# Common batches for two units in the chunked RWKV-7 recurrence

**Profile.** One profiled execution on the slowest core, in us unless ns is written; L12 is line 12 of the kernel. 1 busy time (PEld: TensorE's weight loads), 2 busy tenths in 40 slices (PEclk: granted clock), 3 DMA queues, 4 the chain that ended last, 5 costly groups with the idle time before them and its releaser, 6 DMA issues. The chain is left out here.

```text
span 1195.1 us, 44338 instructions; the slowest of 8 cores (1175.1 to 1195.1 us)
## 1 busy us (share of the span) xinstructions
PE 1091.1 (91%) x20178; PEld 925.0 (77%) x20178; DVE 484.0 (41%) x1176; ACT 482.4 (40%) x976; POOL 234.4 (20%) x210
## 2 busy tenths in 40 slices
PE   5499988879999999999899999899999998899997
PEld 3399975677777777777777777777777897899997
DVE  0701006335546546546445545546544432211003
ACT  4421115345445545545445445455444423131004
POOL 0611210022223232232222222222222200000000
PEclk9599999999999999999999999999998898899999
DMA  7051220040101001001001001000004302999930
GB/s 234 1 185 71 71 98 36 1 132 17 44 3 59 4 3 60 3 4 59 3 4 43 20 3 48 15 3 25 3 3 152 138 4 79 337 346 349 342 150 19
DMA packets 15538, 94.75 MB, mean 79 GB/s; under 512 B 3036, under 2 KB 6888, under 8 KB 8440
## 3 DMA queue, kind: packets, MB, share of 16 engines
q1 hardware_dynamic: 15352, 91.91, 22.6%
HBM read 90.00 MB, written 1.90 MB: 77 GB/s over the span
## 5 line engine op out<-in xcount | busy, mean ns | idle before, releaser
L106 PE MATMUL psum<-h_high,rwkv_w_high_k 128*128 128x384 f32 (+1 forms) x192 | 79.5, 414 | 7.8 <-DVE rwkv_w_low_k L968 5.5
L1047 DVE TENSOR_TENSOR rwkv_Gs<-psum,cst_sb 128x192 f32<-128x192 f32 (+1 forms) x120 | 41.5, 346 | 86.8 <-PE psum L1269 86.1
L106 PE MATMUL psum<-h_high,rwkv_w_high_v 128*128 128x384 f32 (+1 forms) x192 | 76.4, 398 | 0.0
L1269 PEld LDWEIGHTS psum<-rwkv_X,x 32*32 32x32 f32 x4352 | 47.0, 106 | 35.4 <-DVE rwkv_X L1061 28.1
L1269 PE MATMUL psum<-rwkv_X,x 32*32 32x32 f32 x4352 | 57.9, 195 | 17.3 <-DVE rwkv_X L1061 17.2
L751 POOL TENSOR_TENSOR rwkv_pp<-rwkv_cs,rwkv_sg 128x384 f32<-128x384 f32 x16 | 16.0, 1000 | 277.3 <-DVE rwkv_cs L997 277.3
L1269 PEld LDWEIGHTS psum<-rwkv_Gs,rwkv_XQ 32*32 32x32 f32 x4352 | 47.7, 107 | 26.1 <-issue 15.9
L1269 PE MATMUL psum<-rwkv_Gs,rwkv_XQ 32*32 32x32 f32 x4352 | 59.0, 196 | 6.8 <-DVE rwkv_Gs L1047 3.5
L106 PEld LDWEIGHTS psum<-h_high,rwkv_w_high_k 128*128 128x128 f32 x192 | 37.1, 193 | 35.1 <-issue 30.4
L107 PE MATMUL psum<-h_low,rwkv_w_high_k 128*128 128x384 f32 (+1 forms) x192 | 62.6, 326 | 1.2 <-issue 1.2
L108 PE MATMUL psum<-h_high,rwkv_w_low_k 128*128 128x384 f32 (+1 forms) x192 | 62.2, 324 | 1.0 <-issue 1.0
(11 more groups left out here) (310 smaller groups left out, 2622.8 us busy)
## 6 DMA issues: line engine op xcount, KB each, us to landing
end_ring<-in_w_ff SPq DMA_DIRECT2D x14, 2048.0 KB, 34.4
panel_raw<-in_panels SPq DMA_DIRECT2D x10, 1024.0 KB, 6.3
x<-in_w_kv SPq DMA_DIRECT2D x8, 1024.0 KB, 5.2
gate_tiles<-in_w_gates SPq DMA_DIRECT2D x4, 2048.0 KB, 19.3
x<-in_xT SPq DMA_DIRECT2D x4, 1028.0 KB, 15.2
x<-in_w_r SPq DMA_DIRECT2D x8, 512.0 KB, 5.9
end_ring<-in_w_out SPq DMA_DIRECT2D x2, 2048.0 KB, 23.5
x<-in_w_ff SPq DMA_DIRECT2D x2, 2048.0 KB, 36.5
```

Source lines behind the costliest of these rows:

```text
L106: nc.tensor.matmul(out, w_hi, x_hi, start=k == 0, stop=False)
L1047: vec_i.done((f"g{i}", n), nc.vector.tensor_tensor(nc_of(Gs, n), nc_of(YQ, n), over(level[:, i, :], n), ALU.mult))
L1269: last = nc.tensor.matmul(out[r, c, :], stationary(r, c, g % 2), moving(r, c), start=True, stop=True)
```

**Starting point.**

- time, median of 3 runs (lowest to highest): 1199.92 us (1195.77 to 1202.66)
- the profiled execution: time; span of its slowest core: 1197.02 us; 1195.1 us
- spans of the eight cores: 1175.1 to 1195.1 us
- granted TensorE clock of the cores: 0.956 to 0.971 of full speed
- busy: TensorE products; weight loads: 1091.1 us (91%); 925.0 us (77%)
- busy: VectorE; ScalarE; GpSimd: 484.0 us (41%); 482.4 us (40%); 234.4 us (20%)

**Task.**

```python
def wkv_scan(r, w, k, v, a, b, s0):
    """S_t = S_{t-1} diag(w_t) + (S_{t-1} a_t) b_t^T + v_t k_t^T ; y_t = S_t r_t."""
    ...

def rwkv_branch(z, z_prev, wkv0, shift_mu, decay_w0, decay_w2, aaa_a0, aaa_a2, gate_g2,
                k_k, k_a, r_k, lnx_w, lnx_b):
    ...
    logw = -jax.nn.softplus(-(decay_w0 + jnp.tanh(xw) @ decay_w2)) - 0.5
    decay = jnp.exp(-jnp.exp(logw.astype(jnp.float32)))
    a = jax.nn.sigmoid(aaa_a0 + xa @ aaa_a2)
    g = jax.nn.sigmoid(xg) @ gate_g2
    ...
    y, s_T = wkv_scan(r_h, w_h, k_h, v_h, -kk, kk * a_h.astype(jnp.float32), wkv0)
    mu = jnp.mean(y, axis=-1, keepdims=True)
    var = jnp.mean(jnp.square(y - mu), axis=-1, keepdims=True)
    y = ((y - mu) * lax.rsqrt(var + LNX_EPS)).reshape(N, T, RWKV_WIDTH)
    y = y * lnx_w.astype(jnp.float32) + lnx_b.astype(jnp.float32)
    ...
```

**Change tried.** Two lists, `EVEN` and `ODD`, replace `SLOT`. Two units, 12 or 11 chunks, form a group, whose matrices are inverted in common batches of up to 12 chunks over an even and an odd slot (slots 2d and 2d + 1 for units 2d and 2d + 1), and whose folding and hops take the two slots after it; the normalization follows in the next even slot. The loop over slots ends at UNITS + 2 instead of UNITS. Fill steps stand two together, in many places with a hop between them. The tiles of the inverse hold two units (`GC` = 12 chunks), Y and W each get a PSUM bank, folding gets two banks. The rate product no longer goes into the side bank after its readers: it is issued right after decay, from the other 64 rows, into bank 0 or 2. The first block of the trunk's weights is loaded late in the recurrence instead of at its start, and six working tiles take its place in memory. The part of the output that comes from the values is folded with the additions and added by VectorE. The core of the diff:

```diff
+GC = 2 * UC
...
-SLOT = ["weights", "decay", ("fill", 0), "grams", "squares",
-        ("fill", 1), "matrix", "zed",
-        ("fill", 2), "zed_out", ("y", 0), "rate",
-        ("fill", 3), "x0", "emm", "sums", ("y", 1),
-        ("fill", 4), "emm_out", "centre", "key_rate", "enn", ("w", 1), "enn_out",
-        ("fill", 5), ("y", 2), "hop",
-        ("fill", 6), "ksum", "keys", ("w", 2),
-        ("fill", 7), "var", "norms", ("y", 3), "hop",
-        ("fill", 8), "evac_k", "turned_keys", "decays", ("w", 3),
-        ("fill", 9), "keys_out", ("products", "k"), ("y", 4), "hop",
-        ("fill", 10), ("w", 4), "turned",
-        ("fill", 11), "key_rates", "cut_k", "removal", "turned_out", "bonus", "last_y", "hop",
-        ("fill", 12), ("products", "b"), "low_k", "spread", "akv",
-        ("fill", 13), "akv_out", "gate", "receptance", "last_t", "hop",
-        ("fill", 14), "hop",
-        ("fill", 15), "evac_r", "evac_v", "output", "cut_v"]
+EVEN = ["decay", ("fill", 0), ("fill", 1), "squares", "zed", "zed_out",
+        ("fill", 2), "centre", ("fill", 3), ("grams", 0), ("matrix", 0), "rate", "sums",
+        ("fill", 4), ("fill", 5), "emm", "ksum", "emm_out", "key_rate",
+        ("fill", 6), "var", ("fill", 7), ("grams", 1), "enn", ("matrix", 1), "enn_out", "keys", "norms",
+        ("fill", 8), "evac_k", ("fill", 9), ("y", 0), "turned", "x0", "turned_out", "decays", "keys_out",
+        ("fill", 10), "hop", ("fill", 11), ("y", 1), ("turned_keys", 0), ("keys_back", 0), "removal",
+        ("fill", 12), "hop", ("fill", 13), ("w", 1), ("turned_keys", 1), ("products", "k"), ("keys_back", 1), "key_rates", "bonus", "cut_k", "gate",
+        ("fill", 14), "hop", ("fill", 15), ("y", 2), ("products", "b"), "low_k", "receptance",
+        "evac_r", "evac_v", "cut_v"]
+ODD = ["decay", ("fill", 0), "hop", ("fill", 1), ("w", 2), "squares", "rate",
+       ("fill", 2), "hop", ("fill", 3), ("y", 3), "values", "values_out", "sums",
+       ("fill", 4), "hop", ("fill", 5), ("w", 3), ("output", 0), "key_rate",
+       ("fill", 6), "hop", ("fill", 7), ("y", 4), "akv", "ksum", "keys", "akv_out", "norms",
+       ("fill", 8), "evac_k", "hop", ("fill", 9), ("w", 4), "decays", "spread",
+       ("fill", 10), "hop", ("fill", 11), "last_y", "removal", ("products", "k"),
+       ("fill", 12), "hop", ("fill", 13), "last_t", "key_rates", "bonus", "cut_k", "low_k",
+       ("fill", 14), "hop", ("fill", 15), ("products", "b"), "receptance",
+       "hop", ("output", 1), "evac_r", "evac_v", "cut_v"]
...
+        GA, KB, AT, SV = matrix_at, sb("KB", GC, 2, C), sb("AT", GC, C), sb("SV", GC, 2, C)
...
+        XI = sb("XI", GC, C)
...
+        Gs, X, XQ, across = sb("Gs", GC, Q), sb("X", GC, Q), sb("XQ", GC, Q), sb("across", GC, Q)
...
+        members = lambda d: (2 * d, 2 * d + 1)
...
+        group = lambda u: u // 2
...
+        at = lambda t, u: t[:, first(u):first(u) + chunks_of(u)]
...
-        YQ, WQ = (bank(2)[:, i * UC * Q:(i + 1) * UC * Q].rearrange("p (c t) -> p c t", c=UC) for i in range(2))
...
-        FOLD, FOWN = bank(3)[:, 0:UW].rearrange("p (c t) -> p c t", c=UC), bank(3)[:, TAILP:TAILP + OT]
...
-        HOP = bank(4)[:, UW:UW + HD]
...
-        N = bank(4)[:, 0:UW].rearrange("p (c t) -> p c t", c=UC)
...
+        YQ, WQ = (bank(i)[:, 0:GC * Q].rearrange("p (c t) -> p c t", c=GC) for i in (2, 4))
...
+        FOLD, FOWN = [bank(i)[:, 0:UW].rearrange("p (c t) -> p c t", c=UC) for i in (3, 4)], [bank(i)[:, TAILP:TAILP + OT] for i in (3, 4)]
...
+        HOP = bank(3)[:, 0:HD]
...
+        rates = lambda v: bank(0 if v % 2 else 2)
...
-            for s in range(-QUNITS, UNITS + 1):
-                hop = 0
-                for step in SLOT:
-                    if step == "hop":
-                        if "hop" in steps and valid(s) and hop < chunks_of(s):
-                            steps["hop"](s, hop)
+            hop = 0
+            for s in HALVES:
+                if s % 2 == 0:
+                    hop = 0
+                for step in (ODD if s % 2 else EVEN):
+                    name, i = step if isinstance(step, tuple) else (step, None)
+                    if name == "hop":
+                        u, c = 2 * (s // 2) - 2 + hop // UC, hop % UC
+                        if "hop" in steps and valid(u) and c < chunks_of(u):
+                            steps["hop"](u, c)
                         hop += 1
-                        continue
-                    name, i = step if isinstance(step, tuple) else (step, None)
-                    if name in steps:
+                    elif name in steps:
...
+                        pool_p.wait(sp, ("b1", UNITS - 2))
+                        vec_p.wait(sp, ("a", UNITS - 2))
+                        act_p.wait(sp, ("pi", UNITS - 2))
+                        for dst, src, loaded in prefetch:
+                            sp.dma_start(dst, src).then_inc(loaded, 16)
...
-                def rate(v):
-                    side_free(("rate", v))
-                    pe_p.done(("rate", v), nc.tensor.matmul(wide(side, v), lora_w[half[1], pair(v), :], lora_low[half[1], first_col(v):first_col(v) + width(v)], start=True, stop=True))
+                    if v % 2 and valid_group(group(v) - 1):
+                        act_i.wait(pe, ("kb", v - 2))
+                    elif valid_group(group(v) - 2):
+                        act_i.wait(pe, ("last_t", group(v) - 2))
+                        vec_i.wait(pe, ("last_t", group(v) - 2))
+                    pe_p.done(("rate", v), nc.tensor.matmul(wide(rates(v), v), lora_w[half[1], pair(v), :], lora_low[half[1], first_col(v):first_col(v) + width(v)], start=True, stop=True))
...
+                def turned(d):
+                    pe_i.wait(act, ("at", d))
+                    if valid_group(d - 1):
+                        pe_f.wait(act, ("m", d - 1))
+                    for n in members(d):
+                        last = nc.scalar.activation(at(AT, n), nc_of(G[n % 2], n), ACT.Copy)
+                    act_i.done(("at", d), last)
...
+                def level_x(d, i):
+                    pe_i.wait(vec, (f"w{i}", d))
+                    vec_i.done((f"x{i}", d), nc.vector.tensor_tensor(gr(X, d), gr(WQ, d), gr(X, d), ALU.add))
+                    transposed(d, i)
...
+                def level_y(d, i):
                     if i == 0:
 
-                        vec_i.wait(pe, ("ga", n))
-                        after(pe, act_i, "last_t", n - 1)
-                        after(pe, vec_i, "last_t", n - 1)
+                        vec_i.wait(pe, masked(2 * d + 1))
+                        if valid(2 * d + 2):
+                            act_p.wait(pe, ("sig_a", 2 * d + 2))
+                        if d:
+                            act_i.wait(pe, ("last_y", d - 1))
+                            vec_i.wait(pe, ("last_y", d - 1))
                     else:
-                        vec_i.wait(pe, (f"x{i - 1}", n))
-                    pe_i.done((f"y{i}", n), each(n, YQ, lambda r, c, a: GA[r, r.start // HD, c, Q * a:Q * a + Q], lambda r, c: X[r, c, :] if i else ident4[r, :]))
-
-                def level_w(n, i):
-                    vec_i.wait(pe, (f"g{i}", n))
-                    vec_i.wait(pe, (f"xq{i - 1}", n))
-                    pe_i.done((f"w{i}", n), each(n, WQ, lambda r, c, a: XQ[r, c, :], lambda r, c: Gs[r, c, :]))
-
-                def last_y(n):
-
-                    vec_i.wait(pe, (f"x{LEVELS - 1}", n))
-                    for c in range(chunks_of(n)):
+                        vec_i.wait(pe, (f"x{i - 1}", d))
+                    pe_i.done((f"y{i}", d), each(d, YQ, lambda r, c, a: GA[r, r.start // HD, c, Q * a:Q * a + Q], lambda r, c: X[r, c, :] if i else ident4[r, :]))
+
+                def level_w(d, i):
+                    vec_i.wait(pe, (f"g{i}", d))
+                    vec_i.wait(pe, (f"xq{i - 1}", d))
+                    if i == 1 and d:
+                        vec_f.wait(pe, ("n", d - 1))
+                    pe_i.done((f"w{i}", d), each(d, WQ, lambda r, c, a: XQ[r, c, :], lambda r, c: Gs[r, c, :]))
...
+                def solve(d):
+                    act_i.wait(pe, ("last_t", d))
+                    vec_i.wait(pe, ("last_t", d))
+                    if d:
+                        vec_c.wait(pe, ("yb", 2 * d - 1) if tail(2 * d - 1) else ("s", chunks_of(2 * d - 1) - 1, 2 * d - 1))
+                    for u in members(d):
+                        for c in range(chunks_of(u)):
                             for h in range(2):
+                                last = nc.tensor.matmul(FOLD[u % 2][half[h], c, :], at(XI, u)[half[h], c, :], at(KB, u)[half[h], c, h, :], start=True, stop=True)
+                        if tail(u):
+                            for c in own_chunks:
+                                for h in range(2):
+                                    last = nc.tensor.matmul(FOWN[u % 2][half[h], own_at(c)], at(XI, u)[half[h], c, :], RB[half[h], own_at(c)], start=True, stop=True)
+                    pe_f.done(("z", d), last)
...
```

(148 more changed lines are left out.)

362 lines of the change are left out of this document (162 added, 200 removed).

**Outcome.** Run time went up by 5.9%.

The changed kernel takes 1271.38 us (median of 4, 1271.04 to 1271.91) against 1201.1 us for the kernel before; the ratio is 1.0594, with a 95% interval of 1.0559 to 1.0628. It is 70 us slower. Some executions of these programs have the cores of one die at a lower clock than the others; all ratios here leave those out, so they can differ from the ratio of two medians.

What follows compares the result with a forecast made beforehand. The prediction took TensorE's time to bound the recurrence. Its terms, -22 (paired steps), -12 (rate product), -16 (waits) and +18 (ends), sum to -32 us, so 1168 us, range 1142 to 1192.

Steps and rivals of the forecast that it cites:

- TensorE sets the pace: In the recurrence TensorE is busy 94.9 of 100 us, VectorE 53.3, ScalarE 50.1, so only TensorE's time counts.
- the two terms for it: Less TensorE work in the recurrence: 22 us from pairing projection steps and 12 us from the rate product beside decay.
- The projection steps in pairs: Recurrence: pairing some 384 projection steps halves the cost of entering and leaving, 38 us at most, 22 us counted.
- The rate product beside the decay product: Recurrence: the 64-row rate product runs beside decay and its own time goes, 20 us if really so, 12 us counted.
- Waits, 16 us less: Recurrence: paired steps cover VectorE's answers and batches of twice the size pay their start once, saving 16 us.
- The ends, 18 us lost: Start and end of the recurrence: 14 us lost folding the last two units uncovered, 4 us by later first matrices.
- The way to a slower end, 1216 us: Common batches: shared PSUM banks and single buffers cost TensorE about 4 us per double slot, twelve in all; slower: chance 0.10.
- my bare hops of 0.8 us: End of the recurrence: 11 hops with no gate products over them, forecast at about 0.8 us each.

**Why the prediction was wrong.**

It forecast 1168 us, 32 less, and the change cost 70.

- **TensorE sets the pace, so less work on it means less time.** The first half held: its work in the recurrence fell, by some 60 us at full clock, nearly twice the 34 us that the two terms for it promised. The second half failed, because TensorE did not stay busy.
- **The projection steps in pairs, 22 us.** Right in kind and perhaps too small: without the rate product some 45 of those 60 us are left for the pairs and the longer batches together, and no run had the pairs alone. A hop inside a pair is followed after 0.14 us by the next step instead of the 0.25 us between small batches, and in the mean over the recurrence a hop's two instructions took 144 ns at full clock against 242.
- **The rate product beside the decay product, 12 us.** It really runs beside it and is worth more than that: with the two products taken apart, in the kernel with ScalarE's norms moved behind the keys, that kernel was 24 us slower, of which some 15 to 18 us are the products' own time and the rest mostly slow clock.
- **Waits, 16 us less. This is the step that failed.** I reasoned that a pair of steps covers VectorE's answers, and looked at the levels of the inverse alone. Those waits did go. But each engine works through its list in order, and I never laid the lists of ScalarE and VectorE beside each other. In the odd slot ScalarE has four evictions (1.87 us) and the norms with two table loads (3.45 us) ahead of the keys; VectorE has the keys ahead of the state of the next hop; TensorE stands at that hop for 3.5 us. Nor did I see that TensorE would wait for its own list inside the longer batches: 26 us there instead of 7. The idle time from the fourth of the 24 decay products to the last rose from 32 to 81 us, 49 more instead of 16 less.
- **What I left out: the clock.** Behind such a stop TensorE ran 10 to 17 us at 1.2 GHz, and the time in slow stretches rose from 17 to 165 us of that part, which costs some 59 us more. This alone is as much as all the work saved.
- **The ends, 18 us lost.** Net it was 26: the start was 16 us shorter instead of 4 longer, because the work of its slot moved behind, and the last decay product to the trunk took 42 us more. From the last gate product to the trunk it is 35 instead of 8 us, most of it at a clock of 0.50, which my bare hops of 0.8 us did not have: they came every 1.13 us. Most of the other 15 us lie where the DMA engines are busy throughout with the gate and trunk weights: there TensorE was busy 4.0 of 12.2 us, with two stops inside batches, 4.6 and 3.6 us long, and a mean clock of 0.61.
- **The way to a slower end, 1216 us.** It named waits of 4 us in each of the twelve double slots, and ten of 3.5 to 3.7 us came, but it blamed shared banks and single buffers, and had no clock in it; that its waits had about the right size was luck.

The main cause of the outcome is this stop in the odd slot with the slow clock behind it: when ScalarE's norms, and the steps that need them, were moved behind the keys and nothing else was changed, the work stayed the same (500 against 503 us at full clock) and the kernel took 1.0028 times the time of before instead of 1.0594, 68 us less. That stops of such a length bring the clock down by themselves was shown in the kernel before: twelve stops of mostly 3.9 us, 45 us as counted in the trace, cost it 70 us. What keeps the kernel with the norms moved from being faster than the kernel before is the rest: from the fourth to the last decay product 27 instead of 7 us of stops inside batches, three stops of 3.47 us before a hop, 50 instead of 17 us of slow clock, and an end that is 43 us longer, of which gate products spread into the folding gave back about 7 us.

**What to carry to other kernels.**

When engines walk one common list in order, a merge of batches makes each eviction longer and shifts who stands behind whom: follow for every short link of a serial chain (here the state of a hop) what stands ahead of it on its engine, and ahead of that on the next. Keep table loads away from evictions that two other engines wait for. Price a stop of TensorE not by its own length alone but with the slow stretch behind it, and keep some independent products for the last, serial part of a stage. Look inside long batches of small products for stops that wait for no semaphore, above all where weights are loaded.

**What the runs showed of the hardware.**

- With a stop of some 3.9 us in an otherwise full TensorE the clock went to 1.2 GHz for 6.8 us in nine of twelve cases, with one of 3.5 to 3.7 us in the changed kernel for 10 to 17 us, and with three of 3.47 us in the kernel with ScalarE's norms moved behind the keys for 6.8 us each. Even stops of 1.1 to 1.8 us, before the sum of the bonus in that last kernel, were followed by 3.4 or 6.8 us at 1.2 GHz in six of eight cases.
- TensorE can run out of its own instructions in the middle of a batch of small products, where it waits for no semaphore. The 235 such stops of more than 0.3 us on the eight cores of the changed kernel lie multiples of 256 of its instructions apart, and each ended 1.1 to 1.7 us after a 16 KB packet of the instruction queue had landed. They cost 37 us in the changed kernel and 6 us in the kernel before, on the slowest core of each.
- Two fp32 products of 64 rows each, on different halves of the rows and into different PSUM banks, take the time of one: 0.85 us for both at 384 columns.
- A switch of ScalarE's table cost 1.30 us from the load's start to the next activation (579.38 to 580.68), and the load began 0.01 us after the evictions ended. The Trainium skill ("ScalarE: Activation LUTs", section "What ACT_TABLE_LOAD costs") states 1283 ns for the load, which this trace has too (1.28 us), and 1380 ns more for a drain, 2.66 us in all; no such drain is seen here, and the measurement decides.
